# Output stage of a gated pooling and attention block: residual buffers and the order of a tile's steps

### What does this kernel compute?

```python
def reference(x, norm_gain, w_in, pool_w, pool_scale, attn_sinks,
              w_branch_pool, w_branch_attn, w_out, final_gain):
    # x (2, 8192, 1024) float32, DEPTH = 1
    for l in range(DEPTH):
        h = rms_norm(x, norm_gain[l])
        proj = h @ w_in[l]                       # 1024 x 4352
        pool_u, pool_z, q, k, v, attn_z, gate_logits = split(proj)
        pooled = causal_multiscale_pool(pool_u)  # windows 2, 4, 8, 16
        pooled = einsum('bsgc,gcd->bsgd', pooled, pool_w[l]) * pool_scale[l]
        pool_branch = (pooled * silu(pool_z)) @ w_branch_pool[l]
        o = sliding_window_gqa_with_sinks(rope(q), rope(k), v, attn_sinks[l])  # window 128
        attn_branch = (o * silu(attn_z)) @ w_branch_attn[l]
        gates = sigmoid(gate_logits)             # two gates of 1024 channels
        merged = gates[:, :, 0] * pool_branch + gates[:, :, 1] * attn_branch
        x = x + merged @ w_out[l]
    return rms_norm(x, final_gain)
```

### What does the change do?

The residual of an output tile is loaded into one of four buffers in every slab (before, slabs 0 and 1 used two). `o` has no empty first turn. A tile's square, row scale and their bookkeeping hang on a new step `OQ`, planned behind the first half product of the next tile, and its closing product (`OE`) comes behind the next tile's residual sum (`O1`), where it came ahead of it. The DVE, ACT and POOL branches for `O1` at L906, L751 and L432/L435 keep their content.

```diff
--- before.py
+++ after.py
@@ -195,17 +195,20 @@
             yield
 
     def o(s):
-        yield
+
         for t in range(NT):
             pl.add("LR", s, t)
             y = pl.two("O", s, t)
             pl.add("O0", s, t)
             if t > 0:
+                pl.add("OQ", s, t - 1)
+            yield
+            pl.add("O1", s, t)
+            if t > 0:
                 pl.add("OE", s, t - 1)
-            yield
-            pl.add("O1", s, t)
             pl.give(y)
             yield
+        pl.add("OQ", s, 3)
         pl.add("OE", s, 3)
         yield
 
@@ -361,7 +364,7 @@
                     i = na % 2
                     na += 1
             elif st[0] == "LR":
-                i = (2, 3, 0, 1)[st[2]] if st[1] >= 2 else 2 + st[2] % 2
+                i = (2, 3, 0, 1)[st[2]]
             else:
                 continue
             if st[0] == "LR":
@@ -380,7 +383,7 @@
 
         stat = {}
         for st in pl.steps:
-            if st[0] in ("SQ", "O1"):
+            if st[0] in ("SQ", "OQ"):
                 stat[st] = len(stat)
 
         def fresh(seen, name, v):
@@ -490,7 +493,7 @@
                             e.wait_ge(sem("pe_o"), nth[("O1", s - 1, 3)])
                         e.tensor_tensor(out=mT[:, st[2], :], in0=sg0[:, :], in1=sg1[:, :],
                                         op=ALU.add).then_inc(sem("pool_m"), 1)
-                    elif k == "O1":
+                    elif k == "OQ":
                         rstd(stat[st], "act_so", nth[st])
                     elif k == "OE":
                         i = xslot[("LR",) + st[1:]]
@@ -908,7 +911,7 @@
                                                op1=ALU.add).then_inc(sem("dve_res"), 1)
                     elif k == "OE":
                         i = xslot[("LR",) + st[1:]]
-                        j = stat[("O1",) + st[1:]]
+                        j = stat[("OQ",) + st[1:]]
                         if fresh(seen, "fg", 16):
                             e.wait_ge(sem("fg"), 16)
                         e.wait_ge(sem("pool_rstd"), j + 1)
```

More of the change, by code:

```diff
@@ L203, in o @@
             if t > 0:
-                pl.add("OE", s, t - 1)
+                pl.add("OQ", s, t - 1)
             yield
             pl.add("O1", s, t)
+            if t > 0:
+                pl.add("OE", s, t - 1)
             pl.give(y)
             yield
+        pl.add("OQ", s, 3)
         pl.add("OE", s, 3)
```

### What does the profiler show before the change?

One profiled execution on the slowest core, in us unless ns is written; L12 is line 12 of the kernel. 1 busy time (PEld: TensorE's weight loads), 2 busy tenths in 40 slices (PEclk: granted clock), 3 DMA queues, 4 the chain that ended last, 5 costly groups with the idle time before them and its releaser, 6 DMA issues.

```text
span 476.5 us, 7205 instructions; the slowest of 8 cores (470.3 to 476.5 us)
## 1 busy us (share of the span) xinstructions
PE 400.8 (84%) x2296; PEld 196.8 (41%) x2296; DVE 277.1 (58%) x393; ACT 167.8 (35%) x266; POOL 140.9 (30%) x202
## 2 busy tenths in 40 slices
PE   0079768778999998986999998989999996999960
PEld 0066244334444444432444444434444443444420
DVE  3074978869566735787566636994536357422342
ACT  3365244422474425113474425222333331322120
POOL 5102502431335422112355222221414432232221
PEclk9998979998999999998999999998999999999995
DMA  8999699997014000253030000345000003500022
GB/s 162 234 238 207 99 163 214 169 170 135 33 31 148 1 0 1 90 171 139 1 141 37 0 2 1 132 133 178 1 1 1 1 2 132 205 17 1 0 88 88
DMA packets 18115, 42.50 MB, mean 89 GB/s; under 512 B 1312, under 2 KB 5920, under 8 KB 18080
## 3 DMA queue, kind: packets, MB, share of 16 engines
q0 software_dynamic: 11312, 21.63, 22.8%
q1 hardware_dynamic: 6768, 20.43, 13.8%
HBM read 46.90 MB, written 8.39 MB: 116 GB/s over the span
## 4 chain that ended last, share of the span: by engine, by line
PE 61%; DVE 15%; DMA 8%; issue 8%; ACT 3%; POOL 3%; DVEq 0%; ACTq 0%; POOLq 0%; SPq 0%
PE ps L525 34%; PE ps L637 6%; PE ps L626 6%; PE ps L658 5%; PE ps L537 5%; DMA sb_ro<-x_c 3%; DMA sb_xa<-x_c 3%; PE ps L586 3%; DMA out_c<-sb_ro 2%; DVE sb_qkf L800 2%; DVE sb_t L796 2%; DVE sb_t L798 2%; DVE sb_ro L915 1%; ACT sb_sg L751 1%; PE ps L602 1%
## 5 line engine op out<-in xcount | busy, mean ns | idle before, releaser
L525 PE MATMUL ps<-sb_hT,sb_w_in 128*128 128x512 bf16 (+1 forms) x968 | 221.9, 382 | 10.6 <-DVE sb_qkf L800 8.1
L525 PEld LDWEIGHTS ps<-sb_hT,sb_w_in 128*128 128x128 bf16 x968 | 93.8, 101 | 118.9 <-issue 21.3
L491 POOL TENSOR_TENSOR sb_mT<-sb_sg 128x512 bf16<-128x512 f32 x32 | 42.4, 1324 | 136.7 <-DVE sb_sg L899 136.7
L658 PE MATMUL ps<-sb_w_out,sb_mT 128*128 128x512 bf16 x256 | 58.3, 379 | 3.9 <-DVE sb_ro L906 2.5
L895 DVE SCALAR_TENSOR_TENSOR sb_sg<-sb_sg,ps 128x512 f32<-128x512 f32 x32 | 21.9, 684 | 49.4 <-PE ps L626 49.4
L537 PE MATMUL ps<-sb_w_in,sb_hT 128*128 128x128 bf16 (+1 forms) x264 | 41.6, 306 | 7.2 <-DVE sb_hT L777 6.0
L738 ACT ACTIVATE sb_sg<-ps 128x512 f32<-128x512 f32 x32 | 19.1, 596 | 79.7 <-POOL sb_mT L491 64.6
L869 DVE TENSOR_TENSOR sb_PT<-sb_PT,sb_msk 128x1024 bf16<-128x1024 bf16 x32 | 26.8, 837 | 31.9 <-ACT sb_PT L724 31.9
L724 ACT ACTIVATE sb_PT<-ps 128x1024 bf16<-128x1024 f32 x32 | 32.7, 1021 | 14.0 <-PE ps L586 13.7
L658 PEld LDWEIGHTS ps<-sb_w_out,sb_mT 128*128 128x128 bf16 x256 | 24.4, 98 | 31.2 <-issue 4.0
L550 PE MATMUL ps<-sb_idb,sb_xs 128*128 128x128 bf16 x136 | 12.5, 250 | 27.7 <-ACT sb_xs L693 26.5
(11 more groups left out here) (79 smaller groups left out, 439.8 us busy)
## 6 DMA issues: line engine op xcount, KB each, us to landing
sb_xa<-x_c SPq DMA_DIRECT2D x16, 512.0 KB, 6.6
sb_ro<-x_c SPq DMA_DIRECT2D x16, 512.0 KB, 5.9
out_c<-sb_ro POOLq DMA_DIRECT2D x12, 512.0 KB, 3.0
sb_w_in<-w_in_l POOLq DMA_DIRECT2D x2, 2048.0 KB, 41.2
sb_w_in<-w_in_l POOLq DMA_DIRECT2D x3, 1024.0 KB, 45.7
sb_w_out<-w_out_l POOLq DMA_DIRECT2D x1, 2048.0 KB, 57.8
out_c<-sb_xa POOLq DMA_DIRECT2D x4, 512.0 KB, 3.4
sb_w_out<-w_puT_l POOLq DMA_DIRECT2D x1, 1024.0 KB, 25.3
```

What stands on the lines that cost most here:

```text
L491: e.tensor_tensor(out=mT[:, st[2], :], in0=sg0[:, :], in1=sg1[:, :], op=ALU.add).then_inc(sem("pool_m"), 1)
L525: mm = e.matmul(bank(bankof[st], n), lhsT=w_in[:, kc, c0:c0 + 128], rhs=hT[s % 2][:, kc, 0:n], start=(kc == 0), stop=(kc == 7))
L658: mm = e.matmul(bank(y + h), lhsT=mT[:, kc, t * 128:(t + 1) * 128], rhs=w_out[:, kc, h * 512:(h + 1) * 512], start=(kc == 0), stop=(kc == 7))
```

### What were the times without the change?

| | us |
|---|---|
| median of 3 runs | 480.25 |
| lowest, highest | 478.32, 493.95 |
| profiled execution, its own time | 478.33 |
| its span on the slowest core (core 5) | 476.5 |
| spans of the 8 cores | 470.3 to 476.5 |
| busy: PE, DVE, ACT, POOL | 400.8, 277.1, 167.8, 140.9 |
| DVE busy in 181 to 222 us of the span (41.00 us) | 32.48 |

### What did the forecast say?

Where the change acts, the prediction took VectorE's queue order, bank waits and a residual load as setting the pace, not TensorE (84% busy). Gains 4.5 + 3.0 + 2.3 + 0.8 = 10.6 us off 478.33 gave 467.7 us, range 463.5 to 474.0.

### Faster or slower?

Run time went down by 1.5%.

| | before | after |
|---|---|---|
| profiled execution, its own time | 478.33 | 472.0 |
| its span, slowest core | 476.5 (core 5) | 470.3 (core 7) |
| spans of the 8 cores | 470.3 to 476.5 | 467.4 to 470.3 |
| mean of the 8 spans | 473.1 | 469.1 |
| ratio after / before, 95% interval | | 0.9851 [0.9802, 0.9900] |

The change makes the kernel about 1.5% (7 us) faster, so within 2%. The median of all four timed executions of the changed kernel is 487.75 us, because three of them had cores at a lower granted clock; the ratio compares undisturbed executions only.

The account below looks back on a forecast made before the run.

Parts of the forecast that it names:

- within 2%: Whole kernel: outcome class of a time within 2% of the kernel before, given chance 0.38.
- faster by over 2%: Whole kernel: outcome class of a gain above 2%, given chance 0.58.
- The last slab, forecast -4.5 us: Output stage with nothing beside it: sum goes first, so the last sum starts near 460.7 instead of 465.27 us.
- what follows is unchanged: Last slab, after the last residual sum: square, scale, product and store were claimed to stay the same.
- The third slab, forecast -3.0 us: Output stage beside attention: TensorE's 2.5 + 1.3 us bank waits shrink, as sums no longer stand behind a closing product.
- The idle turn, forecast 0: Removed idle first turn: only moves products ahead of next slab's transposes; rotary work still begins with the key chunk.
- The first slab, forecast -2.3: Four buffers remove VectorE's 1.57 us wait for the third tile's residual load; sum-first order removes some smaller stalls.
- The second slab, forecast -0.8: Same residual load lands just in time, its sum has no idle time ahead, VectorE's queue is full: 0.8 us gain.
- The strongest way to slower: Early output products delay next slab's tiles and scores 3.19 us in two slabs, third gives nothing: 482.7 us; slower 0.04.

### Why was the prediction nearly right: the last slab near its forecast, the third not?

Forecast were 467.7 us (range 463.5 to 474.0), 10.6 us less than before; measured were 472.0 us in the profiled execution and a ratio of 0.9851 [0.9802, 0.9900], 7 us less. The direction and the range hold; "faster by over 2%", with 0.58 the likeliest class, did not come. Between the two profiled executions (slowest core, 6.2 us less) the last slab gave 3.4 us of 4.5 forecast, the third slab lost 0.1 where 3.0 were forecast, the first gave 0.7 of 2.3, the second 1.2 where 0.8 were forecast, and 1.0 us arose ahead of all that the change touches. That last part is luck, and the second slab's gain had another reason than the forecast one.

**Main cause, shown.** In the last slab nothing runs beside the output stage, and VectorE's queue set its pace: one tile's closing product, waiting 2.5 us for its row scale, stood ahead of the next tile's sum. With the sum first, from the last gate sum to the start of the last residual sum it takes 12.98 us instead of 17.45. With this order in the last slab alone, and all else as before, the kernel took 0.9925 [0.9895, 0.9955] of its time, 3.6 us less: about half of the whole gain.

**The last slab, forecast -4.5 us: the order right, "what follows is unchanged" wrong.** The last sum came 4.46 us sooner, but from its start to the end of the last closing product it now takes 6.10 us, not 5.02. GpSimd takes its steps in order, and the store of the tile before, which waits for a closing product that has become later, stands ahead of the last tile's row scale: the row sum was out at 460.59 us and the scale began at 461.82. With square and scale planned ahead of that store the stretch was 5.02 to 5.03 us on all cores. Net 3.4 us.

**The third slab, forecast -3.0 us: this is the step that failed most.** The forecast came from TensorE's waits for banks, 2.5 + 1.3 us, taken as nearly all removable. The stretch from the last gate sum of slab 2 to that of slab 3, which holds this output stage beside attention, went from 63.42 to 63.53 us. With the idle first turn of the output stage put back, and the order and buffers kept, it was 62.17: the order was worth 1.25 us and the removed turn took 1.36. The waits changed their place more than their sum: TensorE's scores and attention products came to wait 1.0 + 0.2 us for a residual sum, one output product still 1.5 us, and a transpose of attention's output 0.8 us for a VectorE step that it had not waited for (3.5 us in all, 3.8 before). Even with the turn back two waits of 1.30 us remained, now for the sum alone: a bank pair comes free only when a sum of 1.22 us has ended.

**The idle turn, forecast 0: wrong.** The reason given was that the rotary work (VectorE's turning of Q and K by position, which the next scores need) begins at the same point without the turn. It does, 13.7 us behind the slab's first normalised tile before and after. But with the turn put back and the new order kept it began at 14.4 us, because the first tile's closing product then stood behind the second tile's sum, which waited 2.74 us for its products. So in slabs 0 and 1 the removal brought 0.4 us on cores whose TensorE clock stayed up (39.7 to 39.3, 41.0 to 40.6), and in slab 1 2.1 us on cores with a clock drop (42.7 to 40.6). In slab 2, where the stage gets two turns for one of attention's, it cost the 1.36 us.

**The first slab, forecast -2.3: the mechanism was there, on half of the cores.** Before, VectorE waited 1.0, 0.5, 1.6 and 1.5 us for a residual load on cores 0, 3, 5 and 7, and on the others not at all; it was the fourth tile's load, not the third's as forecast. From the first normalised tile of slab 2 to its first scores, the stretch beside this output stage, it took 38.9 us on three cores without such a wait or a clock drop in it, and 41.6 and 41.7 us on cores 5 and 7, which also had a drop. With four buffers and nothing else changed no core waited, and the kernel took 0.9961 [0.9932, 0.9990] of its time. The wait does not fall on the same cores each time, but it went with the buffers: in every profiled kernel with four of them no core had it, and with two and the new order in the last slab alone it was there again on three of eight cores, 1.1 to 1.6 us. But cores with neither lost 0.4 us by the whole change (38.94 to 39.31): VectorE's queue is full from the key's rotary work to the scores, the new order takes no step out of it, and one addition slowed beside GpSimd now holds up what follows (last section). On the slowest core the load wait was gone (the last rotary multiplication came 35.9 us behind the first normalised tile instead of 37.2), but TensorE's clock was at half for 6.8 us there instead of 3.4, and the stretch still took 41.2 us. So what the slowest core shows of this gain also hangs on a drop that some cores have and others not. The net on the slowest core was 0.7 us (104.34 to 103.62 from the first normalised tile of slab 2 to that of slab 3).

**The second slab, forecast -0.8: -1.3 (median of 8 cores), for another reason.** Before, seven of eight cores had 3.4 us of half clock there, which made the stretch 41.9 us; the one without took 40.25. After, all took 40.6 to 40.7 us, with the drop or without. So a core without the drop lost 0.4 us, and those with it gained 1.3. The removed idle turn did this: with the turn put back and the order and buffers kept, the two cores with a drop took 42.7 us and the six without 41.0.

By whole times, the new order in the last slab alone (3.6 us) and the four buffers alone (1.9 us) add to 5.5 of the 7 us; the rest is inside the intervals. The parts also depend on each other: the new order without the buffers took 1.0102 [1.0059, 1.0146], because a later closing product means a later store and so a later load into the same buffer, for which VectorE then waited up to 6.35 us. The strongest way to slower, early products that push back the next slab's transposes by 3.19 us in two slabs, did not come: the rotary work began 13.7 us behind the first normalised tile before and after. The slowdown that was near was the one that the buffers prevent.

### What carries over to other kernels?

Where an engine's queue holds a step that waits for a round trip through others (sum, square, scale, product), put the next tile's first step ahead of it, above all where nothing else runs; then look at every queue on that round trip, since a step moved on one engine moves what stands behind it on another (here a store ahead of the last scale, 1.08 us). A bank wait in a stage shared with other work is an upper bound, not a gain: ask what takes the slot when it is gone. Before a step that releases a buffer is made later, see that a load into that buffer is not waiting for it.

### What did the runs show of the hardware?

**A clock drop costs only where TensorE has no slack.** Three stretches of core 5 before, slab 1 (columns: us, busy PE, PEld, DVE, ACT, POOL, granted clock, DMA share, GB/s):

```profile
316.00:323.40 7.40, 4.53 (x21) 1.77 (x20) 7.04 (x10) 2.83 (x5) 2.76 (x6) 1.00 0.40 142
323.40:326.80 3.40, 3.40 (x10) 1.16 (x9) 2.37 (x4) 0.60 (x1) 0.00 (x0) 0.50 0.64 176
326.80:330.00 3.20, 3.20 (x17) 1.43 (x16) 0.67 (x2) 1.51 (x2) 0.00 (x0) 1.00 0.87 287
```

The granted clock was 0.50, its 1.2 GHz level, for 3.4 us, behind waits of TensorE of 0.60 and 2.27 us; in the first stretch it was busy 4.53 of 7.40 us. The 16 products ahead of the scores, and with them the scores, were thereby 1.7 us later (41.93 against 40.25 us on core 0, which had no drop). The Trainium skill, "TensorE: Matmul & The Clock Gate", What's actually happening, says that the default state is throttled and that activity releases the throttle; the rows agree in that the fall came behind waiting, but core 0 waited 0.61 and 2.27 us at the same steps and its clock stayed up. TensorE's timeline before the scores of that stretch in the changed kernel, on core 0 with such a drop (317.1 to 320.5):

```profile
317.27 6.95 PE L528 MATMUL ps<-sb_hT,sb_w_in 128*128 128x512 bf16 x24 [2.27 <-DVE sb_qkf L803]
324.06 0.59 PE L589 MATMUL ps<-sb_qT,sb_kZ 128*128 128x512 bf16 x2
```

and on core 3, without one:

```profile
317.03 1.89 PE L528 MATMUL ps<-sb_hT,sb_w_in 128*128 128x512 bf16 x8 [2.27 <-DVE sb_qkf L803]
320.37 3.61 PE L528 MATMUL ps<-sb_hT,sb_w_in 128*128 128x512 bf16 x16 [1.45 <-DVE sb_qkf L803]
323.82 0.59 PE L589 MATMUL ps<-sb_qT,sb_kZ 128*128 128x512 bf16 x2
```

Where the clock stays up, TensorE waits another 1.45 us for VectorE; where it falls, the slower products fill that wait, and both stretches are 40.6 us. Before and after, the drop comes behind the wait of 2.27 us. Before, that was the last wait ahead of the scores, and no slack followed; now it is eight products earlier, since the closing product that stood between the last two rotary steps stands between the two before them. This place comes from the removed idle turn, not from the new order: with the turn put back the closing product stood between the last two again, and the drop cost 1.7 us as before (42.7 against 41.0 us). A longer drop costs even in the changed kernel: in slab 0 the slowest core had 6.8 us of it, from the first of the last two groups of eight products until behind its first scores, and took 41.2 us where cores without a drop took 39.3 (same columns as above):

```profile
215.40:222.20 6.80, 6.05 (x15) 1.95 (x14) 5.29 (x8) 1.21 (x3) 0.00 (x0) 0.50 0.69 207
```

Why one core has the drop and another not is not settled.

**VectorE's addition slowed down beside GpSimd.** In slab 0 after the change, slowest core:

```profile
213.67 1.06 POOL L478 TENSOR_TENSOR sb_pA<-sb_pu 128x527 f32<-128x527 f32 x1
...
214.28 1.00 DVE L810 TENSOR_TENSOR sb_qT<-sb_qkf,sb_t 128x512 bf16<-128x512 f32 x1
```

The rotary addition L810 takes 0.69 us alone; where GpSimd's shifted sum L478 runs beside it (213.67 to 214.73 us) it takes 1.00 us, once in slab 0 and once in slab 1 on each of the 8 cores. The rotary multiplication L803, which reads one input from PSUM, took 0.69 us beside GpSimd as well. Before, the slow addition was the last one, behind the step that frees the bank; after, it is one addition earlier, and the last rotary step comes 0.3 us later. From the first rotary step to the last multiplication VectorE took 21.8 us before and 22.2 after in slab 0; with the idle turn put back, where the slow addition is the last again, it took 21.9. So this accounts for 0.3 of the 0.37 us that cores without a drop lost in slab 0. By the Trainium skill, "GPSIMD Engine Reference", Key points, GpSimd shares its SBUF interfaces with VectorE, with contention for VectorE instructions with two SBUF inputs; this addition has two, and the trace agrees.
